# Small matmuls of the decode samples spread over the quadrants of PSUM

**Trace summary.** How to read it: one execution, slowest core, us unless ns; L and a number is a source line. 1 busy time by engine, 2 the same in 40 slices (tenths; PEclk the granted TensorE clock), 3 DMA queues, 4 the chain that set the end, 5 groups by cost and what they waited for, 6 DMA issues and landing times.

```text
span 963.0 us, 16168 instructions; the slowest of 8 cores (946.0 to 963.0 us)
## 1 busy us (share of the span) xinstructions
PE 851.9 (88%) x5202; PEld 423.0 (44%) x5202; DVE 560.5 (58%) x986; ACT 420.5 (44%) x713; POOL 322.4 (33%) x427
## 2 busy tenths in 40 slices
PE   1387775999888889999999899999999999999996
PEld 1343333554444444444444464444444444444442
DVE  0274583699987676665454532576426763366643
ACT  3137454788676474564133312344324433243310
POOL 4123445587667554473114022111231103300000
PEclk9998897999999997788889979999999999999999
DMA  8999319288624454599999953310152002340002
GB/s 187 204 196 205 73 24 186 57 166 198 166 89 132 98 144 154 159 164 152 190 244 183 169 98 88 88 44 1 29 136 78 25 1 66 88 128 4 1 28 84
DMA packets 51906, 108.94 MB, mean 113 GB/s; under 512 B 10336, under 2 KB 20208, under 8 KB 50544
## 3 DMA queue, kind: packets, MB, share of 16 engines
q0 software_dynamic: 19920, 53.22, 34.6%
q1 hardware_dynamic: 31904, 54.68, 17.2%
HBM read 124.60 MB, written 21.82 MB: 152 GB/s over the span
## 4 chain that ended last, share of the span: by engine, by line
PE 68%; DVE 10%; DMA 7%; issue 7%; POOL 5%; ACT 2%; DVEq 0%; SPq 0%; POOLq 0%; ACTq 0%
PE ps L968 16%; PE ps L964 16%; PE ps L996 16%; PE ps L661 6%; DMA sb_wada<-w_ada 5%; PE ps L834 4%; PE ps L910 2%; PE ps L638 1%; PE ps L674 1%; POOL sb_h L2013 1%; PE ps L653 1%; DMA sb_s_S<-st_ret 1%; PE ps L1051 1%; DMA sb_xt<-xp 1%; DVE sb_xc L1559 1%
## 5 line engine op out<-in xcount | busy, mean ns | idle before, releaser
L968 PE MATMUL ps<-sb_hT,sb_wg 128*128 128x512 bf16 x704 | 172.1, 389 | 0.3 <-DVE sb_aT L1820 0.3
L964 PE MATMUL ps<-sb_hT,sb_wc 128*128 128x512 bf16 x704 | 172.2, 389 | 0.0
L1810 DVE SCALAR_TENSOR_TENSOR sb_ac<-ps,sb_vfm,sb_ac 128x511 f32<-128x511 f32 (+1 forms) x176 | 131.8, 749 | 55.5 <-ACT sb_ac L1318 38.5
L661 PE MATMUL ps<-sb_win,sb_hT 128*128 128x512 bf16 x512 | 129.1, 410 | 0.5
L968 PEld LDWEIGHTS ps<-sb_hT,sb_wg 128*128 128x128 bf16 x704 | 69.9, 100 | 88.3 <-issue 20.3
L964 PEld LDWEIGHTS ps<-sb_hT,sb_wc 128*128 128x128 bf16 x704 | 70.0, 100 | 85.6 <-issue 17.8
L996 PE MATMUL ps<-sb_wdn_hi,sb_aT 128*128 128x512 bf16 x448 | 103.4, 383 | 0.0
L1317 ACT ACTIVATE sb_ucar<-ps 128x2 f32<-128x2 f32 x88 | 15.2, 173 | 200.6 <-PE ps L964 200.6
L1844 DVE TENSOR_TENSOR sb_yt<-ps,sb_gate_f 128x512 f32<-128x512 f32 x32 | 21.8, 690 | 107.7 <-PE ps L996 62.6
L2013 POOL TENSOR_TENSOR sb_h<-sb_xt,sb_sh_row 128x1024 bf16<-128x1024 f32 x26 | 64.4, 2477 | 55.2 <-DVE sb_xt L1459 39.3
L661 PEld LDWEIGHTS ps<-sb_win,sb_hT 128*128 128x128 bf16 x512 | 51.8, 104 | 67.4 <-issue 26.6
(11 more groups left out here) (286 smaller groups left out, 1323.3 us busy)
## 6 DMA issues: line engine op xcount, KB each, us to landing
sb_wada<-w_ada POOLq DMA_DIRECT2D x12, 1024.0 KB, 18.2
sb_tab<-c_rope SPq DMA_DIRECT2D x16, 512.0 KB, 9.3
sb_xt<-x_scr SPq DMA_DIRECT2D x16, 512.0 KB, 4.0
yp<-sb_yt SPq DMA_DIRECT2D x15, 512.0 KB, 4.9
sb_win<-w_in POOLq DMA_DIRECT2D x6, 1024.0 KB, 54.8
sb_x1t<-xp POOLq DMA_DIRECT2D x12, 512.0 KB, 6.8
x_scr<-sb_x1t SPq DMA_DIRECT2D x12, 512.0 KB, 5.3
sb_yt<-x_scr POOLq DMA_DIRECT2D x12, 512.0 KB, 5.7
```

The lines of the kernel that those rows point to most:

```text
L661: i = e.matmul(ps, hT[:, kc, cols(T % 4)], B["win%d" % j][:, kc, :], start=kc == 0, stop=kc == 7)
L964: i = e.matmul(B["ps" + bu][:, :], wc[:, c, kc, :], B["hT0"][:, kc, :], start=kc == 0, stop=kc == 7)
L968: i = e.matmul(B["ps" + bg][:, :], wg[:, c, kc, :], B["hT0"][:, kc, :], start=kc == 0, stop=kc == 7)
L1810: i = e.scalar_tensor_tensor(ac[:, sh:512], B["ps" + bu][:, 0:512 - sh], B["vfm"][:, o:o + 1], ac[:, sh:512], ALU.mult, ALU.add)
```

**Timings so far.**

| | us |
|---|---|
| median of 3 runs | 959.28 (957.31 to 962.37) |
| the profiled execution: its time | 964.58 |
| span of its slowest core (core 0) | 963.0 |
| spans of the other cores | 946.0 to 961.7 |
| TensorE busy in the span | 851.9 (88%) |
| VectorE, ScalarE, GpSimd busy | 560.5, 420.5, 322.4 |

**Reference program.**

```python
proj = h @ w_in                                   # (B, T, 3072)
q, k, v, g_ret, x_lru, g_lru = jnp.split(proj, offs, axis=-1)
...
scores = jnp.einsum('bhid,bhjd->bhij', qc, kc) * dmask
o = (jnp.einsum('bhij,bhjv->bhiv', scores, vc)
     + jnp.einsum('bhid,bhdv->bhiv', qc * q_decay[None, :, :, None], s))   # query times state
s_new = (s * chunk_decay[None, :, None, None]
         + jnp.einsum('bhjd,bhjv->bhdv', kc * k_decay[None, :, :, None], vc))
```

**Modification.** The four heads' query-state products go to partitions 0, 32, 64 and 96 of the bank, in its first 128 columns, and the loop over heads becomes the inner one. VectorE's sum of 16x512 becomes four of 16x128, one per quadrant. The projections go in pairs, alternating between partitions 0 and 32 of one bank: q and k in bank 4 at the first of the two places, v and gate in bank 1 at the second. ScalarE copies both halves out before the bank is free.

```diff
-SP_BANK = ["4", "7", "1", "0"]
+SP_BANK = ["4", "1"]
...
     pe_s_proj(e, B, S, F, 0)
-    pe_s_proj(e, B, S, F, 1)
...
-    pe_s_proj(e, B, S, F, 2)
-    pe_s_proj(e, B, S, F, 3)
+    pe_s_proj(e, B, S, F, 1)
...
-def pe_s_proj(e, B, S, F, j):
+def pe_s_proj(e, B, S, F, pair):
     e.wait_ge(S["s_h"], 1)
-    bank = SP_BANK[j]
-    e.wait_ge(S["d_win%d" % j], 16)
-    pe_fill(e, S, F, bank, "sp", j)
+    bank = SP_BANK[pair]
+    for half in range(2):
+        e.wait_ge(S["d_win%d" % (2 * pair + half)], 16)
+    pe_fill(e, S, F, bank, "sp", pair)
     for kc in range(8):
-        i = e.matmul(B["ps" + bank][0:NS, :], B["s_hT"][:, kc, :], B["win%d" % j][:, kc, :], start=kc == 0, stop=kc == 7)
+        for half in range(2):
+            i = e.matmul(B["ps" + bank][32 * half:32 * half + NS, :], B["s_hT"][:, kc, :], B["win%d" % (2 * pair + half)][:, kc, :],
+                         start=kc == 0, stop=kc == 7)
     i.then_inc(S["full" + bank], 1)
...
-    for h in range(4):
-        for j in range(4):
-            i = e.matmul(B["ps5"][0:NS, cols(h)], B["s_QM"][:, h, j, :], B["s_S"][:, j, h, :], start=j == 0, stop=j == 3)
+    for j in range(4):
+        for h in range(4):
+            i = e.matmul(B["ps5"][32 * h:32 * h + NS, 0:128], B["s_QM"][:, h, j, :], B["s_S"][:, j, h, :], start=j == 0, stop=j == 3)
     i.then_inc(S["full5"], 1)
...
-def act_s_proj(e, B, S, F, j):
-    bank = SP_BANK[j]
-    e.wait_ge(S["full" + bank], F.up(bank, "sp", j))
-    e.activation(B["s_proj"][:, cols(j, 512)], B["ps" + bank][0:NS, :], AF.Copy).then_inc(S["free" + bank], 1)
+def act_s_proj(e, B, S, F, pair):
+    bank = SP_BANK[pair]
+    e.wait_ge(S["full" + bank], F.up(bank, "sp", pair))
+    for half in range(2):
+        i = e.activation(B["s_proj"][:, cols(2 * pair + half, 512)], B["ps" + bank][32 * half:32 * half + NS, :], AF.Copy)
+    i.then_inc(S["free" + bank], 1)
...
-    e.tensor_tensor(osum, B["ps5"][0:NS, :], osum, ALU.add).then_inc(S["free5"], 1)
+    for h in range(4):
+        i = e.tensor_tensor(osum[:, cols(h)], B["ps5"][32 * h:32 * h + NS, 0:128], osum[:, cols(h)], ALU.add)
+    i.then_inc(S["free5"], 1)
```

More of the change, by code:

```diff
@@ L725, in pe_first @@
     pe_scores(e, B, S, F, 1)
-    e.wait_ge(S["free1"], F.up("1", "sp", 2))
-    e.wait_ge(S["free0"], F.up("0", "sp", 3))
+    e.wait_ge(S["free1"], F.up("1", "sp", 1))
     pe_qk(e, B, S, F, 3)
@@ L1208, in act_first @@
     act_s_proj(e, B, S, F, 0)
-    act_s_proj(e, B, S, F, 1)
     act_x(e, B, S, F, 4)
@@ L1232, in act_first @@
     act_square(e, B, S, F, 7, None)
-    act_s_proj(e, B, S, F, 2)
-    act_s_proj(e, B, S, F, 3)
+    act_s_proj(e, B, S, F, 1)
     act_gn(e, B, S, F, 0)
@@ L1755, in dve_s_rope @@
     e.wait_ge(S["sq"], 9)
-    for j in range(4):
-        e.wait_ge(S["free" + SP_BANK[j]], F.up(SP_BANK[j], "sp", j))
+    for pair in range(2):
+        e.wait_ge(S["free" + SP_BANK[pair]], F.up(SP_BANK[pair], "sp", pair))
     n = 0
```

**Outcome.** New time over old: 0.9918, so faster.

The changed kernel took 953.3 us (median of 7 runs, 952.6 to 955.54) against 959.28 us before (median of 7 runs, 955.13 to 964.53). The ratio is 0.9918 with a 95% interval of 0.9893 to 0.9943: faster by 5 to 10 us, as forecast (952.5 us, range 946 to 959). The profiled execution's slowest core is core 5 with 951.1 us; the other cores have 938.2 to 950.0.

What follows compares the result with a forecast made beforehand. TensorE was taken to set the pace where the change acts and in the feed-forward stage. Groups 7.8 - VectorE 1.0 + projections 0.9 = 7.7 us saved, less about 1 us for transfers, gave 952.5 us, range 946 to 959.

Steps and rivals of the forecast that it cites:

- The size of the block's saving: Query-state groups on TensorE: overlapping quadrants at 0.06 us per record save 1.8 to 2.1 us each, some 7.8 us.
- VectorE's price: Sum behind each query-state group: four operations instead of one cost some 0.25 us more, 1 us in all; TensorE waits.
- The projections: Paired projections on TensorE: first pair saves 1.75 us, counted by half (0.9 us); second pair saves nothing.
- the load of the modulation weights: In the chain of waits: 5% of it, may swallow the first projection pair's saving, hence counted by half.
- The transfers: Transfers of the state: about 1 us of the saving lost there, while the feed-forward stage starts earlier by the rest.
- The sum: Whole kernel: 7.8 - 1.0 + 0.9 = 7.7 us saved, less about 1 us lost in transfers; 952.5 us predicted.
- The way in which the time would have been slower: Query-state records: no overlap, weight loads exposed, 0.2 us each instead of 0.115, about 11 us added, 970 us; slower: 0.09.

**Why the prediction was right, and which of its steps were not.**

The main cause is shown: four neighbouring products that go to four PSUM quadrants overlap on TensorE. Each group's block of 32 fp32 records fell from 3.65 to 1.07 us: single records started 0.109 us apart before, and now four start within about 0.03 us, with each next four about 0.109 us after the four in front. With this part of the change alone the kernel took 952.64 us, a ratio of 0.9919, against 0.9918 with all of it. The same products in the same quadrants, but with four neighbours in one quadrant, took 2.39 us per block and 958.98 us in all, a ratio of 0.9979 whose interval holds 1. The Trainium skill, page "TensorEngine Tiling (Array Packing)", section "Theoretical Speedup", gives up to 4x for a dimension of 32 or less; the trace's 3.65 / 1.07 is 3.4x.

**The size of the block's saving.** Predicted: 1.8 to 2.1 us per group, at 0.06 us per record, the fastest step seen between two products with a weight load each. That step failed: the records took 0.033 us each on average, and within four neighbours they started 0.006 to 0.02 us apart. A step seen between products in one full array was no floor for products in different quadrants. The larger saving in the late groups was also misread: 4.32 us was the block of a core at a granted clock of 0.81, and on the cores of before without such a stretch all four blocks took about 3.65 us. There the blocks saved 4 x 2.58 = 10.3 us, not 7.8.

**VectorE's price.** Predicted: about 0.25 us more per group, with TensorE waiting for it. The wait was right, the size half of what was measured (and the two rows that it came from, 0.68 and 0.88 us, differ by 0.20): the sum went from 0.68 to 1.18 us, and TensorE's waits for it grew from 2.7 to 4.8 us on core 5, 0.5 us per group, 2.1 us in all. With three of the four sums left out the kernel took 950.0 us, 3.3 us less than after the change, so the sum is on the path. The 3.3 us is more than the change's price, as that run has less to add than the kernel before had (0.28 us against 0.68), and its clock fell for a shorter time, too. The Trainium skill, page "TensorEngine Tiling (Array Packing)", section "PSUM Bottleneck", says that tiling speeds up TensorE and not the evacuation of PSUM, which may become the bottleneck. The trace agrees as far as TensorE's waits go, with 4.8 us instead of 2.7 over the four groups.

**The projections.** Predicted: half of the first pair's 1.75 us stays, the second pair saves nothing. The part on the second pair was right: TensorE's wait for VectorE's rotary sum behind it grew from 1.06 to 2.79 us, by all that the pair saved. The part on the first pair failed: the pair took 1.90 instead of 3.62 us, a new wait of 0.62 us for VectorE stands behind it, and at the next large product 0.9 us of the 1.7 was left (3.08 us from the pair's start instead of 4.01). That is the half that was forecast, but it came to nothing in the kernel's time: with the projections alone the ratio was 1.0054, and on cores without a long stretch at a granted clock of 0.81 the groups alone took 945.8 us and the whole change 946.2. Where the 0.9 us went was not traced, so that the load of the modulation weights took it, as the forecast feared, is not shown. Why the ratio is above 1 was not settled; more cores had such a stretch in those runs (18 of 72, before 32 of 176).

**The transfers.** Predicted: about 1 us lost in transfers of the state. No run shows this term: TensorE's wait for the load of the next group's state was 0.8 to 2.4 us in all on the four cores of before without the 0.81 stretch, and 0 to 2.8 us on the eight cores after the change, 1.7 and 1.6 us on average.

**What the prediction didn't have.** TensorE's clock. Behind each group, after a short block and waits for VectorE, the granted clock fell to 0.50 for several microseconds, where before, on cores without the 0.81 stretch, it fell behind some groups only. Between the first and the fourth block, core 5 lost 3.4 us of full clock before and 8.5 us after (the sum over stretches of 2 us of one minus the granted clock, times 2). Not all of it is on the path: three blocks saved 7.7 us, the sum took back 1.6 us, and 4.1 us were left, so the clock and all else took back about 2 us. This share is found by subtraction; no run changed the clock alone.

**The sum.** Predicted 7.7 us less about 1 us; measured 6.0 us by the medians and 7.9 us by the ratio (0.0082 x 959.28), with 5.5 to 10.3 us in its interval. The mechanism was right, but that the sum came so near was luck in good part: a saving that was too small stood beside a price that was too small, a projection term that was worth nothing, and a clock that wasn't counted. The way in which the time would have been slower, quadrants that do not overlap and weight loads that show, fell with the block of 1.07 us.

**What to carry to other kernels.**

Small products that fill 32 columns or less of the array are worth spreading over quadrants when neighbours in the instruction order go to different ones: placement with the wrong loop order got half of the block's saving here (2.39 against 1.07 us, from 3.65), and no time clear of noise, with four sums to pay for in either order. Then price what reads the quadrants: an operation that took one instruction over 512 columns became four and went from 0.68 to 1.18 us, on the path because the bank has to be free before TensorE goes on. And a product that ends ahead of a wait for another engine is worth nothing however much shorter it gets: the second pair of projections became 1.72 us shorter, and the wait behind it as much longer.

**What the runs showed of the hardware that I had not expected.**

- A block that got 2.58 us shorter, with waits behind it, was followed by a granted clock of 0.50 behind every group, where on cores without the 0.81 stretch it had stayed at 1.00 behind one or two of the four: at 0.50 a product of 512 columns took 0.59 us instead of 0.38 in the records.
- Records of products in four different quadrants (fp32, 128 columns, each with its own weight load) started 0.006 to 0.02 us apart, while within a quadrant the step stayed at about 0.109 us: 0.033 us per record on average over the block.
- Eight records on one quadrant and then eight on the next took 2.39 us per block of 32, against 3.65 us all on one: the next quadrant's first record started with the fifth of the eight in front. Why just then stays open.
- The long stretch at a granted clock of 0.81, on 32 of 176 cores before and on 5 of 136 with the groups changed (the groups alone and after the change), sets in on two neighbouring cores together: all 32 cores of before that had it were such pairs, 0 with 1, 2 with 3 and so on. What starts it was not tried.
